# All cached keys and values loaded from fp32 DRAM into the mixer's ring, with new places for the mixer's units

### Which function is being tuned?

```python
def trunk_layer(x, pos, conv_buf, ret_s, mem_k, mem_v, ...):
    x = x + 0.5 * swiglu(rmsnorm(x, g_ffn1), w1a, w3a, w2a)
    h = rmsnorm(x, g_mix)
    proj = h @ w_in                                 # conv group and retention group
    ...
    x = x + jnp.concatenate([conv_out, ret_out], axis=-1) @ w_out
    x = x + cross_attn(rmsnorm(x, g_ca), mem_k, mem_v, w_cq, w_co)
    x = x + 0.5 * swiglu(rmsnorm(x, g_ffn2), w1b, w3b, w2b)
    return x, new_buf, new_s

def cross_attn(h, mem_k, mem_v, w_q, w_o):
    q = (h @ w_q).reshape(b, l, CA_HEADS, CA_HEAD_DIM).astype(F32)
    s = jnp.einsum('blhd,bmhd->bhlm', q, mem_k.astype(F32)) * (CA_HEAD_DIM ** -0.5)
    p = jax.nn.softmax(s, axis=-1)
    o = jnp.einsum('bhlm,bmhd->blhd', p, mem_v.astype(F32)).reshape(b, l, D_MODEL)
    return o.astype(h.dtype) @ w_o
```

### What does the change do?

The `CKd` tensor, its 24 casts, its two semaphores and its 24 loads on SyncE's queue are gone; all 32 `ck` blocks are now loaded by the branch of GpSimd's queue that served 8 of them. The blocks of the other semaphore family (`lm` in place of `lh`) follow from that. The digits of `PLACES` are all chosen anew (cut here to the first and the last two of the strings), so every unit of the mixers may stand elsewhere among the FFN's.

```diff
 PLACES = (
-    "n62350ca5490007115g370i620",
+    "k37521d94a247011080a407b00",
...
-    "402302i3o10cb01",
-    "l110000000",
+    "80240a460ct570a",
+    "6010000000",
 )
 def from_cast(d):
-    return d[0] == "T" or (d[0] == "CK" and (d[1] == 1 or d[2] % 2 == 1))
+    return d[0] == "T"
@@ plan_casts
     spots = {("T", 0): [...],
-             ("T", 1): [...],
-             ("CK", 0): [i for i, u in enumerate(ORDER) if u[0] == "r1" and u[1] == 0 and u[2] == "A" and u[3] < 8],
-             ("CK", 1): [i for i, u in enumerate(ORDER) if u[0] == "f" and u[1] == 3]}
+             ("T", 1): [...]}
@@ gpsimd: cast
-            if k == "T":
-                eng.dma_start(out=self.Td[l, j], in_=d["toep"][l, j]).then_inc(*T.up("tcast%d" % l, j, 16))
-            else:
-                eng.dma_start(out=self.CKd[l, j], in_=d["ck"][l, j]).then_inc(*T.up("kcast%d" % l, j, 16))
+            eng.dma_start(out=self.Td[l, j], in_=d["toep"][l, j]).then_inc(*T.up("tcast%d" % l, j, 16))
@@ sync: load
-            elif dd[0] == "CK" and from_cast(dd):
-                sp.wait_ge(*self.emptied(dd))
-                sp.wait_ge(*T.at("kcast%d" % dd[1], 15))
-                eng.dma_start(out=self.slot(dd), in_=self.CKd[dd[1], dd[2]]).then_inc(*T.up(self.wname(dd), dd, 16))
```

More of the change, by code:

```diff
@@ L336 @@
 PLACES = (
-    "n62350ca5490007115g370i620",
[L338 to L347, removed]
-    "402302i3o10cb01",
-    "l110000000",
+    "k37521d94a247011080a407b00",
+    "u04240110000000101000000100001400010100000100000000010110000100010000100010000010000000010000000010000110000100001000010"
+    "000100000001000011301003110000030000100120000000010201010100000001000000001100101102001010100000102000000010010000100000"
+    "0100100100101001010010100100100001001001001010100100000001110000c",
+    "4522102331042000030124211010212021000207013015b0010034730000033010014100330001021065018045b00013303000011100126111000030"
+    "0006j613212134210b11000231182012225420001616060",
+    "a02001101310000102000100102010500001001101011200010010010000011010000010110020010112000010300010210011020012010001110010"
+    "300001014010100000311400300001030010a00040001000020002010100000000100000001103001080140300100000201003000010110102201000"
+    "211000011100100100302011000111001100010101011000120011001121110f1",
+    "0c1011201000200000060000000100000021100010020010000600300010121030003120100110010202001330110000510001200130030112010012"
+    "01211001020401111007101410111100011020115101045",
+    "80240a460ct570a",
+    "6010000000",
 )
@@ L506, in plan_casts @@
     spots = {("T", 0): [i for i, u in enumerate(ORDER) if u[0] == "f" and u[1] == 0 and u[2] in (3, 4, 5, 6, 7)],
-             ("T", 1): [i for i, u in enumerate(ORDER) if u[0] == "f" and u[1] == 2 and u[2] in (3, 4, 5, 6, 7)],
-             ("CK", 0): [i for i, u in enumerate(ORDER) if u[0] == "r1" and u[1] == 0 and u[2] == "A" and u[3] < 8],
-             ("CK", 1): [i for i, u in enumerate(ORDER) if u[0] == "f" and u[1] == 3]}
+             ("T", 1): [i for i, u in enumerate(ORDER) if u[0] == "f" and u[1] == 2 and u[2] in (3, 4, 5, 6, 7)]}
     for (k, l), where in spots.items():
-        js = range(5) if k == "T" else [b for b in range(16) if from_cast(("CK", l, b))]
-        for n, j in enumerate(js):
-            at.setdefault(where[n * len(where) // len(js)], []).append((k, l, j))
+        for j in range(5):
+            at.setdefault(where[j * len(where) // 5], []).append((k, l, j))
     return at
@@ L571, in __init__ @@
         self.Td = nc.dram_tensor("Td", [2, 5, 128, 4096], BF16, kind="Internal").ap()
-        self.CKd = nc.dram_tensor("CKd", [2, NB_S, 128, 4096], BF16, kind="Internal").ap()
         self.KVd = nc.dram_tensor("KVd", [2, 128, 4096], BF16, kind="Internal").ap()
```

### Where does the old version spend its time?

One profiled execution on the slowest core, in us unless ns is written; L12 is line 12 of the kernel. 1 busy time (PEld: TensorE's weight loads), 2 busy tenths in 40 slices (PEclk: granted clock), 3 DMA queues, 4 the chain that ended last, 5 costly groups with the idle time before them and its releaser, 6 DMA issues.

```text
span 3951.1 us, 65996 instructions; the slowest of 8 cores (3932.7 to 3951.1 us)
## 1 busy us (share of the span) xinstructions
PE 3852.2 (97%) x23536; PEld 2151.3 (54%) x23536; DVE 1996.1 (51%) x3976; ACT 1131.4 (29%) x2133; POOL 313.7 (8%) x538
## 2 busy tenths in 40 slices
PE   7999989999999999999999999999999999999998
PEld 4666545555555666566654454454445566564443
DVE  3444556553455566544454655544445566435344
ACT  3121422145431123233332211343324221442112
POOL 0000011000000100100000101000000001000000
PEclk9999999999999999999999999999999999999999
DMA  7777676847844456867756247734665437332443
GB/s 153 154 149 133 78 111 123 196 87 144 149 79 75 86 89 146 135 104 109 114 87 75 52 94 153 142 65 103 136 141 96 68 56 158 61 65 58 76 90 100
DMA packets 169528, 423.81 MB, mean 107 GB/s; under 512 B 82592, under 2 KB 93600, under 8 KB 150816
## 3 DMA queue, kind: packets, MB, share of 16 engines
q0 software_dynamic: 78752, 305.43, 48.0%
q1 hardware_dynamic: 90464, 114.18, 10.6%
HBM read 696.26 MB, written 65.92 MB: 193 GB/s over the span
## 4 chain that ended last, share of the span: by engine, by line
PE 93%; DMA 4%; DVE 1%; issue 1%; ACT 1%; POOL 0%; DVEq 0%; SPq 0%; ACTq 0%; POOLq 0%
PE ps L712 45%; PE ps L725 23%; PE ps L937 6%; PE ps L784 6%; PE ps L962 3%; PE ps L773 3%; DMA Ud<-mt 1%; DMA mring<-w_in 1%; PE ps L915 1%; PE ps L883 1%; PE ps L1025 1%; DMA xT<-x 1%; PE ps L698 1%; PE ps L992 1%; PE ps L688 1%; PE ps L1014 1%
## 5 line engine op out<-in xcount | busy, mean ns | idle before, releaser
L712 PE MATMUL ps<-hF,fring 128*128 128x352 bf16 (+2 forms) x10240 | 1890.3, 344 | 15.2 <-DVE hF L1391 13.2
L712 PEld LDWEIGHTS ps<-hF,fring 128*128 128x128 bf16 x10240 | 997.0, 98 | 836.1 <-issue 40.4
L1427 DVE TENSOR_TENSOR gT<-sg,ps 128x512 bf16<-128x512 f32 (+2 forms) x640 | 379.0, 593 | 1272.6 <-PE ps L712 1121.7
L1410 DVE SCALAR_TENSOR_TENSOR xT<-ps,xT 128x384 f32<-128x384 f32 (+2 forms) x1440 | 843.0, 596 | 314.2 <-PE ps L725 165.0
L725 PE MATMUL ps<-gT,fring 128*128 128x512 bf16 (+2 forms) x5120 | 944.4, 343 | 3.4 <-DVE xT L1410 3.4
L1124 ACT ACTIVATE sg<-ps 128x512 f32<-128x512 f32 (+2 forms) x640 | 332.6, 521 | 1507.7 <-PE ps L712 1501.2
L725 PEld LDWEIGHTS ps<-gT,fring 128*128 128x128 bf16 x5120 | 497.3, 98 | 409.5 <-issue 7.5
L784 PE MATMUL ps<-mring,hM 128*128 128x512 bf16 (+1 forms) x1088 | 255.3, 387 | 13.7 <-DMA mring<-w_in 11.5
L937 PE MATMUL ps<-hM,mring 128*128 128x352 bf16 (+2 forms) x1280 | 232.9, 342 | 0.0
L1072 ACT ACT_TABLE_LOAD x157 | 201.4, 1283 | 2.8
L937 PEld LDWEIGHTS ps<-hM,mring 128*128 128x128 bf16 x1280 | 125.0, 98 | 103.6 <-issue 0.5
(11 more groups left out here) (144 smaller groups left out, 2138.3 us busy)
## 6 DMA issues: line engine op xcount, KB each, us to landing
fring<-w1a POOLq DMA_DIRECT2D x64, 512.0 KB, 7.2
fring<-w3a POOLq DMA_DIRECT2D x64, 512.0 KB, 10.3
fring<-w2a POOLq DMA_DIRECT2D x64, 512.0 KB, 8.0
fring<-w1b POOLq DMA_DIRECT2D x64, 512.0 KB, 6.4
fring<-w3b POOLq DMA_DIRECT2D x64, 512.0 KB, 8.8
fring<-w2b POOLq DMA_DIRECT2D x64, 512.0 KB, 7.0
mring<-Td SPq DMA_DIRECT2D x26, 1024.0 KB, 6.8
mring<-w_in POOLq DMA_DIRECT2D x24, 1024.0 KB, 12.1
```

What stands on the lines that cost most here:

```text
L712: q = mm(PF[key][:, 0:w], lhsT=self.wk(dd)[:, k, c0:c0 + 128], rhs=hF[:, k, o:o + w], start=(k == 0), stop=(k == 7))
L1410: q = stt(out=xT[:, dc, x0:x0 + w], in0=P[key][:, 0:w], scalar=scale, in1=xT[:, dc, x0:x0 + w], op0=ALU.mult, op1=ALU.add)
L1427: tt_(out=self.gT[:, fc, o:o + w], in0=self.sg[n % 2][:, 0:w], in1=PF[key][:, 0:w], op=ALU.mult).then_inc(*T.up("gT", (s, g, fc, t), frees ...
```

### What were the times without the change?

| what | value |
|---|---|
| time, three runs | 3952.35, 3960.8 and 4414.86 us, median 3960.8 us |
| the profiled execution's own time | 3952.95 us |
| its span, slowest core (core 4) | 3951.1 us |
| span and mean granted TensorE clock, all cores | 3932.7 to 3951.1 us, 0.986 to 0.990 |
| TensorE matmul busy | 3852.2 us, 97% |
| VectorE, ScalarE, GpSimd busy | 1996.1, 1131.4, 313.7 us |
| chain that ended last | PE 93%, DMA 4%, DVE 1%, ACT 1%, issue 1% |
| DMA, as shares of 16 engines' span | GpSimd's queue q0 48.0%, SyncE's queue q1 10.6% |

### What happened to the run time?

Slower: a run takes 0.82% more time than it did.

The changed kernel takes 3981.2 to 3993.2 us and the kernel before 3945.4 to 3960.8 us, without the executions in which the cores of one or both dies ran at a lower clock, on both sides. The ratio is 1.0082, with a 95% interval of 1.0063 to 1.0101. The forecast was 3945 us, with a range up to 3990 us; the median of all six executions of the changed kernel is 3991.2 us.

What follows compares the result with a forecast made beforehand. The prediction took TensorE to bound the kernel. From 3961 us it took 5 us for waits on cached blocks and 10 us for the new places, giving about 3945 us, with a range of 3905 to 3990 us.

Steps and rivals of the forecast that it cites:

- TensorE bounds the kernel, and its matmuls stay the same: Whole kernel: TensorE is busy 3852.2 of 3951.1 us, idle 98.9 us; matmuls keep their number and shape.
- The copies run in the background, so dropping them frees DMA time and next to no path: Casts and plain loads of 24 blocks: dropping the loads frees some 90 us of DMA time; path gain 5.3 us at most.
- The direct load is slower at the place where it is needed, by 3.1 us for 8 loads of layer 0, and four buffers hide most of it: Layer 0, 16 blocks in about 140 us: direct loads land in 9.4 us against 6.3; four ring buffers hide most.
- The new places give 10 us: Units moved by the new places: waits of every kind can shift either way; a gain of 10 us was assumed.
- The strongest way to the slower side: Direct loads crowd FFN weights on the casting queue, 3 us per 32 blocks; worse places; 4045 us. Over 2% slower: chance 0.04.

### Why was the prediction wrong?

The main cause of the 0.8%: where layer 0 uses its cached blocks, the cast from fp32 takes longer than the work between two blocks can hide. With all blocks direct TensorE waits 26.0 us for them in the mean of the cores, against 4.3 us before, and comes out of the longest waits at a lower clock. With the values of each block left out, so half its bytes, and nothing else changed, the waits are 2.5 us and the kernel takes 3936 to 3951 us, where the changed kernel took 3977 us on the same chip.

- *TensorE bounds the kernel, and its matmuls stay the same.* This held: 23536 matmuls, busy for 97% of the span before and after.
- *The copies run in the background, so dropping them frees DMA time and next to no path.* With the new places this held: between 430 and 720 us, where eight of the casts stood, TensorE idled 14.2 us with the copies kept and 15.2 to 17.9 us without them, in the mean of the cores. With the old places it missed: there the stretch held 16.9 us of idle with the copies and 6.2 us without. So with the old places the copies had a price, about 11 us of idle, while with the new places dropping them gave nothing back. That the casts held back what TensorE waited for there is argued from these figures; no run drops the casts alone.
- *The direct load is slower at the place where it is needed, by 3.1 us for 8 loads of layer 0, and four buffers hide most of it.* This is the step that failed. The mechanism was named, but its cost was set to nothing in the sum. In its place the waits for blocks rose from 4.3 to 26.0 us. Two things were mis-sized. First, the landing: 9.4 us was the median for a direct block when every second block of layer 0 came over the copy. With all of them direct, the median was 11.9 us. Second, the budget: each block had 8.7 us of time, and the prediction only asked whether a load that is 3.1 us slower hides in it, as if the casting queue had nothing else to do. In the changed kernel the same 160 us also carried 12 FFN weight loads of 0.5 MB and two of 1 MB for `w_co`. These are the queues in that stretch (905 to 1065 us), as packets, MB and share of 16 engines, of the kernel before and then of the changed one:

```profile
DMA packets 4585, 25.80 MB, mean 161 GB/s; under 512 B 494, under 2 KB 573, under 8 KB 2268
## 3 DMA queue, kind: packets, MB, share of 16 engines
q0 software_dynamic: 3197, 16.91, 63.3%
q1 hardware_dynamic: 1375, 8.71, 17.5%
```

```profile
DMA packets 4048, 23.32 MB, mean 146 GB/s; under 512 B 441, under 2 KB 441, under 8 KB 1977
## 3 DMA queue, kind: packets, MB, share of 16 engines
q0 software_dynamic: 4036, 23.16, 84.7%
```

  Casting cost 0.633 x 160 / 16.91 = 6.0 us per MB, the plain load 0.175 x 160 / 8.71 = 3.2 us per MB. The 25.6 MB of both queues, all cast, want 25.6 x 6.0 = 154 of 160 us, an estimate from these rows. The new places ask for more still, as the stretch shows with the new places and the copies kept:

```profile
q0 software_dynamic: 3600, 18.88, 68.3%
q1 hardware_dynamic: 1584, 8.85, 16.0%
```

  Here a cast costs 0.683 x 160 / 18.88 = 5.8 us per MB, and the 27.7 MB, all cast, want 161 of 160 us by the same estimate. With all blocks direct the engines were as busy (84.7% for the casting queue, against 84.3% for both queues) and got only 23.2 MB through. So four buffers did not help. The chain shows how it goes on: each load starts when a block's last matmuls free a buffer, so a late block makes the next one late.
- *A lower clock was not in the sum at all.* In the 200 us of layer 0's blocks the granted clock on the slowest cores was 0.93 to 0.94 with whole blocks and 1.00 with half blocks. Over the kernel, the same 23536 matmuls took 3853.8 us and 3837.0 us. The 16.8 us between them come on top of 21.9 us of waits. The Trainium skill, in "TensorE: Matmul & The Clock Gate", section "HAM oscillation — how this bites in real kernels", describes a kernel that drops back to the lower rate at each wait for a DMA. The trace agrees in part: eight matmuls of a block's keys took 0.97 us ahead of a wait of 5.3 us and 1.87 us behind it, but behind waits of 3.2 and 3.3 us, at 1019 and 1056 us, they took 1.03 us.
- *The new places give 10 us.* They gave nothing: 1.0004 [0.9989, 1.0020] alone. They added waits of 4 us for the norm's output and 7 us for a residual add, and TensorE's busy time was lower by about as much (3838.5 against 3852.2 us). The sum also started high, at 3961 us, where the kernel before takes 3952.6 us in the mean of the 3945.4 to 3960.8 us compared here.
- *The strongest way to the slower side.* Direct loads crowding the casting queue was the right story and its price, 3 us for each of 32 blocks, was too high: 8 waits of 3.4 us in the mean (27.5 / 8, slowest core), six of them in layer 0. With layer 0 as it was and layer 1 direct, the kernel took 3944.7 us in one execution, within the spread of the kernel before. What the story had wrong is the queue. With the blocks read as bf16 from the copy, but by the casting queue, the kernel took 1.0018 of the time before and waited 4.6 us for blocks. The Trainium skill, in "DMA: Bandwidth & Descriptors", section "Issuing engines are not separate DMA queues", says that transfers of all issuing engines end on the same 16 DMA engines and interleave. This run agrees in the main, though the median landing rose from 5.6 to 8.6 us with the change of queue.

Why the direct path costs 0.7 to 0.8% with the new places and 0.3% with the old ones can be read from the traces in the main. TensorE's idle time, in means over the cores:

| stretch | old places, copies | old places, direct | new places, copies | new places, direct (timed twice) |
|---|---|---|---|---|
| 430 to 720 us | 16.9 us | 6.2 us | 14.2 us | 17.9 and 15.2 us |
| layer 0's blocks, 900 to 1100 us | 8.4 us | 22.4 us | 7.9 us | 22.7 and 21.6 us |
| layer 1's blocks, 2670 to 2980 us | 0.6 us | 2.5 us | 0.6 us | 7.5 and 6.7 us |

In layer 0 the direct loads cost some 14 us with either set of places. With the old places the dropped casts gave back 10.7 us earlier in the kernel; with the new ones they gave back nothing, and layer 1 cost 4 to 5 us more. The clock adds to it: with the new places the mean granted clock was 0.9925 with the copies kept and also with half blocks, and 0.988 to 0.989 with whole direct blocks. No run took one of these parts away by itself, so their shares stay open, and so does why dropping the casts gave something back with the old places and nothing with the new.

### What carries over to other kernels?

A transfer that casts is dearer than one that copies, per byte that lands (here 6.0 against 3.2 us per MB over 16 DMA engines). So a bf16 copy made when the DMA engines have time can pay for itself, though it adds traffic: it moves bytes out of the stretch where the DMA engines are the limit. It is not free where it is made either: with the old places, the stretch with the casts lost 10.7 us of idle time when they went. Before such a copy is dropped, add up everything that the stretch must cast, all weights included, and hold it against the length of the stretch, not the one load against its share. And count a wait of TensorE at more than its length where the matmuls behind it turn out slower, as here.

### What did the runs show of the hardware that was not expected?

- In the time of the kernel, the cast cost more than the queue that issues the load; in the landing the two cost alike. With the new places, 1 MB of bf16 landed, as a median, in 5.6 us by SyncE's queue, in 8.6 us by GpSimd's queue without a cast, and in 11.9 us with one from 2 MB of fp32; half of that block landed in 7.0 us. The kernel took 1.0004, 1.0018, 1.0082 and 0.9987 of the time before.
- Waits for blocks of at most 5.2 us each, 25.0 us in sum on the slowest core, came with 16.8 us more of busy time for the same matmuls than when those waits were 3.1 us.
